# Depthwise-convolution taps redistributed between the input units, the first gate and the heads

## The edit

The tuple of a layer has one number fewer: the numbers per key head and per query head become a list with one number for each of the 10 heads.

| taps | layer 0 before | layer 0 after | layer 1 before | layer 1 after |
|---|---|---|---|---|
| per pair of convolution units (8 pairs) | 10 | 12 | 8 | 8 |
| per unit of the first gate (8 units) | 6 | 6 | 5 | 7 |
| heads 0 and 1 (keys), each | 3 | 3 | 2 | 2 |
| heads 2 to 7, each | 6 | 6 | 5 | 5 |
| head 8, head 9 | 6, 6 | 2, 0 | 5, 5 | 2, 0 |
| behind the heads | 10 | 4 | 14 | 6 |
| done before the attention | 192 | 192 | 162 | 162 |
| per attention tile | 1 | 1 | 2 | 2 |

```diff
--- before.py
+++ after.py
@@ -53,7 +53,7 @@
 U_CQ, U_CKV, U_KR, U_LR, U_GQ, U_GK, U_GA, U_GG = 0, 3, 5, 6, 7, 9, 11, 15
 IN2_CHUNKS = (U_LR, U_GK, U_GK + 1, U_GQ, U_GQ + 1, 0, 1, 2, 3, 4, U_KR) + tuple(range(U_GA, U_GA + 8))
 IN2_FIRST = 4
-TAPS_AT = ((10, 6, 3, 6, 10, 1), (8, 5, 2, 5, 14, 2))
+TAPS_AT = ((12, 6, (3, 3, 6, 6, 6, 6, 6, 6, 2, 0), 4, 1), (8, 7, (2, 2, 5, 5, 5, 5, 5, 5, 2, 0), 6, 2))
 UQ_ITEMS = (4, 5, 0, 1, 2, 3, "rope0", "rope1", "rope2", 6, 7, 8, 9, 10, 11, 12, 13)
 
 
@@ -1998,7 +1998,7 @@
                 else:
                     dve.wait_ge(on(0, "x_saved"), 16)
                 V.memset(AR[:, CONV_IN:CONV_IN + TW], 0.0)
-                per_pair, per_gate, per_key, per_head, behind_heads, per_tile = TAPS_AT[l]
+                per_pair, per_gate, per_head, behind_heads, per_tile = TAPS_AT[l]
                 done, unit0 = 0, RING[l, "conv"] * SLOTS + SLOTS
                 dve.wait_ge(units_split, unit0)
                 for c in range(CH):
@@ -2042,7 +2042,7 @@
 
                 for j in range(KV_HEADS + HEADS):
                     head_norm(j)
-                    done = conv_taps(l, done, per_key if j < KV_HEADS else per_head)
+                    done = conv_taps(l, done, per_head[j])
                 done = conv_taps(l, done, behind_heads)
 
                 def more_taps():
```

## What the kernel has to compute

```python
def depthwise_conv(t, w, b):
    k = w.shape[0]
    y = lax.conv_general_dilated(
        t, w[:, None, :], window_strides=(1,), padding=[((k - 1) // 2, k // 2)],
        dimension_numbers=('NWC', 'WIO', 'NWC'), feature_group_count=t.shape[-1])
    return y + b

def conformer_conv(u, dw_w, dw_b, ln_g, ln_b, pw_w, pw_b):
    a, gt = jnp.split(u, 2, axis=-1)
    h = depthwise_conv(a * jax.nn.sigmoid(gt), dw_w, dw_b)
    h = jax.nn.silu(layer_norm(h, ln_g, ln_b))
    return h @ pw_w + pw_b
...
        z = h @ w_in[l] + b_in[l]          # q, k, v, convolution, pool and gate columns
        q, k, v = qkv_heads(z, q_gain[l], k_gain[l])     # per-head RMS norm, then rotation
        attn = latent_attention(q, k, v, k_ctx, v_ctx)   # softmax over 768 keys
        m = gates[0] * attn + gates[1] * conv + gates[2] * pool
```

## Baseline

| | |
|---|---|
| median of 3 runs | 3486.83 us (3484.53 to 3493.95) |
| the profiled execution | 3492.35 us, its span 3490.6 us |
| TensorE matmul busy | 3280.6 us, 94% |
| VectorE busy | 1965.0 us, 56% |
| ScalarE busy | 1179.1 us, 34% |
| GpSimd busy | 846.5 us, 24% |

### Profiler output for the unedited kernel

The page is one execution under the profiler, slowest core; times in us unless marked ns, Lnnn a source line. Parts: engine busy times, 40 slices in busy tenths (PEclk is TensorE's granted clock), DMA queues, the critical chain, the costliest instruction groups (busy, mean ns, idle before and its releaser), DMA issues.

```text
span 3490.6 us, 43799 instructions
## 1 busy us (share of the span) xinstructions
PE 3280.6 (94%) x15988; PEld 2563.1 (73%) x15988; DVE 1965.0 (56%) x2693; ACT 1179.1 (34%) x1636; POOL 846.5 (24%) x336
## 2 busy tenths in 40 slices
PE   6999799999989999989999999899999999999997
PEld 4778677788778888866776777688866766677665
DVE  4778986643475252556698854655465523253333
ACT  2112253223233121233235334332234343442533
POOL 1001101222222322220030233344442221331211
PEclk9999999999999999999999999999999889998999
DMA  6541101112111221225510123233331110221111
GB/s 258 171 165 63 37 1 43 43 48 91 60 49 54 67 66 61 66 73 187 184 56 12 61 67 115 73 97 96 96 106 61 55 55 25 73 85 49 55 43 55
DMA packets 72955, 272.08 MB, mean 78 GB/s; under 512 B 8544, under 2 KB 9056, under 8 KB 71904
## 3 DMA queue, kind: packets, MB, share of 16 engines
q1 hardware_dynamic: 71360, 256.04, 22.2%
q10 hardware_dynamic: 1440, 13.89, 1.1%
HBM read 264.66 MB, written 5.24 MB: 77 GB/s over the span
## 4 chain that ended last, share of the span: by engine, by line
PE 82%; DVE 9%; ACT 3%; DVEq 2%; issue 2%; DMA 1%; ACTq 1%; SPq 0%
PE ps L519 47%; PE ps L772 11%; PE ps L485 4%; PE ps L600 2%; PE ps L721 2%; PE ps L526 2%; DVE arena L1916 2%; DVE x L1924 2%; PE ps L908 1%; PE ps L588 1%; PE ps L885 1%; PE ps L621 1%; PE ps L743 1%; PE ps L1006 1%; PE ps L987 1%
## 5 line engine op out<-in xcount | busy, mean ns | idle before, releaser
L448 POOL TENSOR_TENSOR w_lo<-w_raw,w_hi 128x1024 fp32r<-128x1024 f32 x332 | 846.3, 2551 | 2604.7 <-ACT w_hi L1103 2604.5
L1103 ACT ACTIVATE w_hi<-w_raw 128x1024 fp32r<-128x1024 f32 x380 | 399.2, 1054 | 641.5 <-PE ps L519 311.0
L519 PE MATMUL ps<-act_hi,w_hi 128*128 128x512 f32 x2656 | 563.6, 361 | 7.6 <-DVE arena L2083 2.0
L519 PE MATMUL ps<-act_lo,w_hi 128*128 128x512 f32 x2656 | 545.8, 354 | 0.0
L519 PE MATMUL ps<-act_hi,w_lo 128*128 128x512 f32 x2656 | 545.2, 354 | 0.0
L519 PEld LDWEIGHTS ps<-act_hi,w_hi 128*128 128x128 f32 x2656 | 436.2, 188 | 125.9 <-issue 50.1
L519 PEld LDWEIGHTS ps<-act_hi,w_lo 128*128 128x128 f32 x2656 | 436.2, 188 | 73.9
L519 PEld LDWEIGHTS ps<-act_lo,w_hi 128*128 128x128 f32 x2656 | 436.0, 188 | 73.8 <-issue 0.5
L1924 DVE SCALAR_TENSOR_TENSOR x<-arena,vec,x 128x512 f32<-128x512 f32 x336 | 232.4, 719 | 0.2 <-issue 0.2
L1916 DVE SCALAR_TENSOR_TENSOR arena<-arena,vec 128x783 f32<-128x783 f32 (+1 forms) x240 | 229.7, 957 | 0.0
L1778 DVE SCALAR_TENSOR_TENSOR x<-ps,mod,x 128x512 f32<-128x512 f32 x96 | 60.2, 658 | 288.2 <-PE ps L519 238.1
(11 more groups left out here) (314 smaller groups left out, 4592.7 us busy)
## 6 DMA issues: line engine op xcount, KB each, us to landing
w_raw<-in_weights SPq DMA_DIRECT2D x380, 512.0 KB, 3.5
arena<-in_ada_w SPq DMA_DIRECT2D x75, 512.0 KB, 4.8
tmp<-in_ada_w SPq DMA_DIRECT2D x21, 512.0 KB, 5.2
x<-in_x SPq DMA_DIRECT2D x2, 1536.0 KB, 20.0
x<-in_x ACTq DMA_DIRECT2D x1, 3072.0 KB, 10.1
x_mid<-x ACTq DMA_DIRECT2D x1, 3072.0 KB, 9.7
x<-x_mid ACTq DMA_DIRECT2D x1, 3072.0 KB, 10.0
arena<-in_pool_w ACTq DMA_DIRECT2D x2, 1024.0 KB, 4.8
```

The source lines that it names most:

```text
L448: nc.gpsimd.tensor_tensor(WL[:, w], raw, WH[:, w].bitcast(f32), ALU.subtract).then_inc(units_split, 1)
L519: last = nc.tensor.matmul(ps(t, a, b), w[:, s * UNIT + k * P:s * UNIT + (k + 1) * P], act[:, k * TOK + a:k * TOK + b], start=(n == 0 and k ...
L1103: nc.scalar.activation(WH[:, s * UNIT:(s + 1) * UNIT], RAW[:, (s % 2) * UNIT:(s % 2 + 1) * UNIT], ACT.Copy).then_inc(hi_done, 1)
```

## Timing with the edit

Run time stayed within half a per cent, down by 0.46%.

The kernel with the change took 3474.71 us (median of 9 runs, 3472.52 to 3483.15), the kernel before, in 9 runs, 3493.95 us (3484.53 to 3498.52). The ratio is 0.9954, 95% interval 0.9942 to 0.9967; that is 16.1 us of 3493.95 us (11.5 to 20.3). It is faster by over 0.3%, and so is the whole interval (0.33% at its upper end). The profiled execution took 3474.28 us, its span is 3472.5 us.

A forecast was written before the change was run, and what follows sets the result against it. The gain was bounded by the waits ahead of both layers' first exponentials, 10.74 + 5.45 = 16.2 us; less 1 us for the block end and 2 us for GpSimd's splits, about 13 us remained: 3474 us, range 3468 to 3481.

The forecast's parts named there:

- the two waits of 16.2 us: ScalarE's idle time ahead of each layer's first attention exponential, 10.74 us in layer 0 and 5.45 us in layer 1; upper bound.
- two deductions of 3 us: At the ninth head's norm and at the maximum: 1 us for delayed TensorE, 2 us for GpSimd's splits, taken off the bound.
- VectorE's maximum, not TensorE or ScalarE, ends the wait: Layer 0's attention start: scores from 407.13 us, table loaded at 411.17 us, exponential only at 421.91 us, because VectorE works off taps.
- the gain is capped at the end of the table load: Layer 0's first exponential: only the 10.74 us of idle time after the table load at 411.17 us can be won.
- sixteen taps make VectorE ready some 16 us earlier in layer 0, and about 11 us in layer 1: Ahead of the first maximum: 1.06 us per tap in layer 0; layer 1 estimated at two thirds of that by token counts.
- the two layers' gains add, 10.7 + 5.4: At both attention starts: 10.74 us from layer 0 plus 5.45 us from layer 1, an upper bound of 16.2 us.
- the convolution units and the gate have room for the taps: Convolution units: two more taps per pair add 8 us of VectorE work, 68 of 78 us, still under TensorE.
- The way to a slower kernel: Layer 0's 16 convolution units: late low weight halves cost TensorE about 1 us each, giving 3490 us; chance of slower 0.03.
- The deduction of 1 us: Layer 0, ahead of the ninth head's norm: the end of a channel block's taps delays TensorE by about one tap's time.
- The deduction of 2 us: At the attention's maximum: GpSimd's splits, which so far stretched taps, will meet the maximum instead, costing 2 us.

## Afterwards

### Why the prediction was right, and where its terms were off

The change moves 16 of VectorE's convolution taps (one multiply and add over a channel block each) per layer from the attention heads to the earlier convolution units (layer 0) and first gate (layer 1). The main cause of the measured gain is that VectorE no longer comes late to the attention's first maximum. Ahead of it ScalarE's first exponential had waited 10.74 us in layer 0 and 5.45 us in layer 1; with the change it follows its table load at once, and the stretches that end there are 8.9 and 4.7 us shorter. With only 8 taps moved from behind all the heads of layer 0 to its convolution units, and all else as it was, the kernel took 3477.82 us against 3491.9 us (ratio 0.9963); with the last heads' taps only moved behind them, same total, 3490.54 us (ratio 1.0003).

The forecast was 3474 us, 13 us less, from the two waits of 16.2 us less two deductions of 3 us; measured were 3474.71 us, and 16.1 us less by the ratio of the two medians of 9 runs, 18.1 us by the spans. Point by point:

- That VectorE's maximum, not TensorE or ScalarE, ends the wait, and that the gain is capped at the end of the table load: right. The exponential now starts 0.02 us behind the table load in layer 0, and VectorE stands idle for 10.07 us until TensorE's scores. The cap is real: with layer 1 left alone, moving eight taps gave a start at 411.40 us, and moving all sixteen one at 412.18 us, no earlier.
- That sixteen taps make VectorE ready some 16 us earlier in layer 0, and about 11 us in layer 1: too small both times, at no cost to the forecast. Measured from the start of the units (in layer 1 from the end of the gate) it was ready 20.2 and 14.0 us earlier, as instructions that GpSimd's work had stretched were no longer beside it.
- That the two layers' gains add, 10.7 + 5.4: right within the noise. Layer 0 alone gave 9.8 us and layer 1 alone 5.2 us, together 15.0 against 16.1 us for both.
- That the convolution units and the gate have room for the taps: right. TensorE stayed busy 238.10 of 238.10 us there in layer 0 and 139.77 of 139.80 us in layer 1; so the low halves of the weights, which VectorE makes between the taps, were not late. The way to a slower kernel, about 1 us lost per convolution unit, did not come.
- The deduction of 1 us because a channel block now ends (its two accumulators are added) ahead of the ninth head's norm in layer 0: about right for the end itself, too small for what the heads lost. TensorE's wait there rose from 3.39 to 4.09 us. Its scores began about 1.8 us later against the start of the units, part of it at a low clock behind the wait. That part is not the end's alone: in two kernels where no end had moved there and the wait was 3.28 and 3.40 us, the scores also began 0.5 and 0.9 us later. In layer 1, where such an end moved ahead of the third head, a wait rose from 2.10 to 2.80 us; the forecast had not looked there.
- The deduction of 2 us because GpSimd's weight splits (it makes the low halves of later weights) would meet the maximum: this step failed. The maxima took 0.96 us with GpSimd at work, as they do without it. What the splits cost before, 4.1 us on a sum and a copy between the taps of layer 0, went away; only a later scaling took 0.96 us more. The price was carried over from instructions that work in SBUF to ones that read PSUM.
- The clock was left out of the sum. The attentions became 2.5 and 1.2 us shorter; TensorE's granted clock in the first 7 us behind the wait was 0.64 before and 1.00 after in layer 0.

By the spans the sum is 16.2 us for the two waits, less 2.6 us lost among the heads (1.8 and 0.8 us), plus 3.7 us in the attentions, plus 0.8 us in all other stretches: 18.1 us. The 3 us deducted lie close to the 2.6 us lost, but for partly other reasons, which is luck. The attentions, put at nothing, are why the result lies on the better side of the 13 us. The clock behind the wait explains about half of what layer 0's attention gained; the cause of the other half, a later dip of the clock that is gone, stays open.

That 3474 us came within 1 us of the measured time is luck too. It starts from the median of the first 3 runs of the kernel before, 3486.83 us; the median of all 9 was 3493.95 us, from which 13 us less would be 3481 us. The difference itself was underestimated by 3 us, inside its interval of 11.5 to 20.3 us.

### What to carry to other kernels

Filler work in front of a hand-over should be counted to the instruction that the next engine needs first, and moved only until that engine's own lower bound ends the wait: here 8 of the 16 taps in layer 0 did it, and moving the other 8 brought no further gain and made VectorE idle. What was moved also moves its block ends, so look which hand-over they fall in front of. And price a contention by the operands of the instructions that will be there, and a wait with the clock that follows it: 13.2 us of idle TensorE cost about a further microsecond in the work behind them (four score matmuls alone took 2.93 instead of 1.56 us).

### What was not expected of the hardware

- Maxima over a 128x768 score tile in PSUM took 0.96 us with GpSimd working and without, while beside GpSimd's work a sum of two SBUF tiles took 3.17 instead of 1.03 us, a copy 2.59 instead of 0.63 us and a scaling in SBUF 1.58 instead of 0.62 us. Of two sums of 128x512 under one GpSimd instruction, the one with an input in PSUM took 0.68 us and the one with both in SBUF 2.12 us.
- An idle time charged to one instruction can wander: with identical code in layer 1, ScalarE waited 5.45 us ahead of the exponential in two kernels and 0.20 and 0.24 us in two others, where TensorE waited 5.9 us in all between the heads instead of 2.3; the stretch differed by 0.8 us. The kernels differ in which VectorE instructions met GpSimd's.
- Stretches without any change differ between executions by 3 us (1164.7 to 1167.7 us from layer 0's pool units to the end of layer 1's first gate), so a single span does not show an effect of that size.
